# Moving the state outputs and two late loads of a hybrid recurrent layer on Trainium2

## What was changed

Five transfers of states (`o_S`, `o_m`, `o_C`, `o_h`, `o_conv`) are issued behind the last weight unit in SyncE's queue, in the same order, with the same waits. Besides `o_C` they are `o_S` (128 x 512 float32, 256 KB), `o_conv` (24 KB), `o_h` (4 KB) and `o_m` (a few bytes). The loads of `xo` and `gfb` are issued by GpSimd right behind the load of `gates`, at the mLSTM's state product (`mC`), each with a semaphore of its own. `gfb` is placed over `wm`, the mLSTM's three weight blocks, which are read for the last time by then; before, it lay over part of the buffer of `gates`.

```diff
+        wm_at = top[0]
         wm = at("wm", [P, 3, H, P])
...
-        gfb = at("gfb", [OWN, D_MODEL], t_at + up32(8 * H * (P + 1)))
+        gfb = at("gfb", [OWN, D_MODEL], wm_at)
...
-                if u == UNIT0["up", 2]:
-                    sp_.wait_ge(s("sgo"), 1)
-                    sp_.dma_start(io["o_S"], sgo[:]).then_inc(s("out"), 16)
-                    sp_.dma_start(io["o_m"], om[:]).then_inc(s("out"), 16)
-                    sp_.wait_ge(s("cno"), 1)
-                    sp_.dma_start(io["o_C"], cno[:]).then_inc(s("out"), 16)
-                    sp_.wait_ge(s("oh"), 1)
-                    sp_.dma_start(io["o_h"], oh[:]).then_inc(s("out"), 16)
-                    sp_.dma_start(io["o_conv"], oconv[:]).then_inc(s("out"), 16)
                 if u == 0:
...
                 else:
                     sp_.dma_start(raw[SLOT[u]], io["w"][u]).then_inc(s(f"ring{SLOT[u]}"), 16)
 
+            sp_.wait_ge(s("sgo"), 1)
+            sp_.dma_start(io["o_S"], sgo[:]).then_inc(s("out"), 16)
+            sp_.dma_start(io["o_m"], om[:]).then_inc(s("out"), 16)
+            sp_.wait_ge(s("cno"), 1)
+            sp_.dma_start(io["o_C"], cno[:]).then_inc(s("out"), 16)
+            sp_.wait_ge(s("oh"), 1)
+            sp_.dma_start(io["o_h"], oh[:]).then_inc(s("out"), 16)
+            sp_.dma_start(io["o_conv"], oconv[:]).then_inc(s("out"), 16)
             sp_.wait_ge(s("fco"), 2)
             sp_.dma_start(io["o_f"], of[:]).then_inc(s("out"), 16)
...
-                        dve.wait_ge(s("rows_in"), 32)
+                        dve.wait_ge(s("xo_in"), 16)
                         split(loads[:3])
...
-                        dve.wait_ge(s("rows_in"), 48)
+                        dve.wait_ge(s("gf_in"), 16)
                         v.tensor_tensor(yg, xo[:, part(0)], gfb[:, part(0)], ALU.mult).then_inc(s("yg"), 1)
...
                 pool.wait_ge(*mls("mC"))
                 pool.dma_start(gates[:], io["bgate"].partition_broadcast(OWN)).then_inc(s("rows_in"), 16)
+                pool.wait_ge(s("job"), JOBS.index(("rx", 3)) + 1)
+                pool.wait_ge(s("xnl"), KD + 1)
+                pool.dma_start(xo[:], io["xo"]).then_inc(s("xo_in"), 16)
+                pool.wait_ge(s("mtok_mm"), 4)
+                pool.dma_start(gfb[:], io["gf"].partition_broadcast(OWN)).then_inc(s("gf_in"), 16)
...
-                if what == "br" and i == 0:
-
-                    pool.wait_ge(s("job"), len(FRONT))
-                    pool.dma_start(xo[:], io["xo"]).then_inc(s("rows_in"), 16)
-                if what == "up" and i == 2:
-
-                    pool.wait_ge(s("mixed"), 6)
-                    pool.dma_start(gfb[:], io["gf"].partition_broadcast(OWN)).then_inc(s("rows_in"), 16)
```

## What the kernel has to compute

```python
proj = rmsnorm(x, norm_mix_g) @ w_in + b_in          # q, k, v, gates, mLSTM, RG-LRU inputs
o_gla, S_new = gla_chunked(...)                      # output o_S
o_m, C_new, n_new, m_new = mlstm_chunked(...)        # outputs o_C and o_m
o_r, h_new = rglru(...)                              # output o_h; the convolutions' last inputs: o_conv
mix = sum(g3[b] * (o_b @ w_branch_b) for b in range(3))
x = x + mix @ w_out                                  # x here: the core's own rows, tile xo
u = rmsnorm(x, norm_ffn_g) @ w_up
u_a, u_b = split(causal_dwconv(u))
x = x + (gelu(u_a) * u_b) @ w_down
y = rmsnorm(x, norm_f_g)                             # norm_f_g here: tile gfb
```

## Baseline

| what | value |
|---|---|
| median of 3 runs | 369.28 us |
| range of the runs | 368.53 to 408.72 us |
| profiled execution, its own time | 372.91 us |
| span of its slowest core | 371.1 us |
| spans of its 8 cores | 366.9 to 371.1 us |
| TensorE busy | 349.3 us, 94% of the span |
| VectorE, ScalarE, GpSimd busy | 67%, 58%, 38% |
| DMA | 80.86 MB, mean 218 GB/s |

### Profiler output for the unedited kernel

How to read it: one execution, slowest core, us unless ns; L and a number is a source line. 1 busy time by engine, 2 the same in 40 slices (tenths; PEclk the granted TensorE clock), 3 DMA queues, 4 the chain that set the end, 5 groups by cost and what they waited for, 6 DMA issues and landing times.

```text
span 371.1 us, 5041 instructions; the slowest of 8 cores (366.9 to 371.1 us)
## 1 busy us (share of the span) xinstructions
PE 349.3 (94%) x1786; PEld 235.4 (63%) x1786; DVE 247.1 (67%) x475; ACT 216.6 (58%) x354; POOL 139.4 (38%) x85
## 2 busy tenths in 40 slices
PE   8799998999999999999999999999999899989991
PEld 8699786698999997775464433344555455446551
DVE  1659777916458744898953892648467686769882
ACT  3843683234254624554768921447688789786952
POOL 1055620090223321571350000428458767577000
PEclk9899999989999999989999999999999999999997
DMA  7995800341122116797777599999999999999911
GB/s 176 320 269 140 315 6 2 90 138 57 58 68 104 57 58 193 263 291 252 215 243 263 190 313 290 339 335 367 286 320 336 321 335 295 328 345 332 337 42 30
DMA packets 22945, 80.86 MB, mean 218 GB/s; under 512 B 2878, under 2 KB 3150, under 8 KB 22850
## 3 DMA queue, kind: packets, MB, share of 16 engines
q1 hardware_dynamic: 22144, 77.26, 64.6%
q0 software_dynamic: 704, 3.14, 3.0%
q10 hardware_dynamic: 72, 0.14, 0.1%
HBM read 79.35 MB, written 1.19 MB: 217 GB/s over the span
## 4 chain that ended last, share of the span: by engine, by line
PE 60%; DMA 17%; DVE 12%; ACT 6%; issue 3%; SPq 1%; DVEq 0%; ACTq 0%
PE ps L557 46%; DMA raw<-w 15%; DVE wlo L473 3%; DMA xr<-x 3%; PE ps L810 2%; ACT whi L942 2%; PE ps L777 1%; DVE bcum L1408 1%; PE ps L571 1%; PE ps L707 1%; PE ps L761 1%; PE ps L585 1%; PE ps L763 1%; DVE ps L1318 1%; DVE wal L1373 1%
## 5 line engine op out<-in xcount | busy, mean ns | idle before, releaser
L473 POOL TENSOR_TENSOR wlo<-raw,whi 128x1024 fp32r<-128x1024 f32 x50 | 123.7, 2486 | 146.8 <-ACT whi L942 146.8
L942 ACT ACTIVATE whi<-raw 128x1024 fp32r<-128x1024 f32 x97 | 99.3, 1052 | 28.1 <-DMA raw<-w 22.5
L473 DVE TENSOR_TENSOR wlo<-raw,whi 128x1024 fp32r<-128x1024 f32 x47 | 74.3, 1609 | 13.6 <-ACT whi L942 12.7
L557 PE MATMUL ps<-xnh,whi 128*128 128x258 f32 x176 | 38.3, 300 | 3.7 <-DVE xnl L1284 2.3
L557 PE MATMUL ps<-xnh,wlo 128*128 128x258 f32 x176 | 36.6, 291 | 0.0
L557 PE MATMUL ps<-xnl,whi 128*128 128x258 f32 x176 | 36.4, 289 | 0.0
L557 PEld LDWEIGHTS ps<-xnh,whi 128*128 128x128 f32 x176 | 28.6, 197 | 5.1 <-DVE xnl L1284 3.6
L557 PE MATMUL ps<-whi,xn2h 128*70 128x512 f32 x66 | 30.7, 466 | 0.0
L557 PEld LDWEIGHTS ps<-xnh,wlo 128*128 128x128 f32 x176 | 28.5, 197 | 0.0
L557 PEld LDWEIGHTS ps<-xnl,whi 128*128 128x128 f32 x176 | 28.2, 196 | 0.0
L557 PE MATMUL ps<-raw,xno 128*70 128x512 f32 x64 | 28.0, 593 | 0.0
(11 more groups left out here) (358 smaller groups left out, 654.3 us busy)
## 6 DMA issues: line engine op xcount, KB each, us to landing
raw<-w SPq DMA_DIRECT2D x138, 512.0 KB, 15.7
xr<-x SPq DMA_DIRECT2D x4, 516.0 KB, 9.8
gates<-bgate POOLq DMA_DIRECT2D x1, 840.0 KB, 9.8
wm<-wm POOLq DMA_DIRECT2D x1, 768.0 KB, 5.5
o_C<-cno SPq DMA_DIRECT2D x1, 516.0 KB
raw<-w SPq DMA_DIRECT2D x2, 256.0 KB, 6.5
bd<-bd POOLq DMA_DIRECT2D x1, 512.0 KB, 6.5
con<-con SPq DMA_DIRECT2D x1, 455.5 KB, 13.4
```

The source lines that it names most:

```text
L473: eng.tensor_tensor(wlo[SLOT[u]], raw[SLOT[u]], whi[:, PLACE[u] % HS].bitcast(F32), ALU.subtract)\
L557: ins = mm(*args, **flags)
L942: func(whi[:, j % HS], raw[SLOT[u]], ACT.Copy).then_inc(s("hi"), 1)
```

## Measured

The edit saved 0.76% of the run time.

| | before | changed |
|---|---|---|
| median | 369.33 us (9 runs) | 367.27 us (9 runs) |
| ratio to before | | 0.9924, 95% interval 0.9901 to 0.9947 |
| profiled execution, its own time | 372.91 us | 365.76 us |
| spans of the 8 cores in it | 366.9 to 371.1 us | 361.4 to 364.0 us |

Ratios and means of spans leave disturbed runs out. The ratio means 0.76% of 369.3 us, 2.8 us, and its interval reaches from 2.0 to 3.7 us; the two medians as they stand differ by 2.1 us. The two profiled executions differ by 7.1 us, far more. So the traces show what changed, and the ratio says how much.

The account below looks back on a forecast made before the run. Weight stream and TensorE, close together, were taken as the bound. Of 4.2 us of transfers removed, about 3 us could return; 369.28 - 2.8 gave 366.5 us, range 364.7 to 369.2 us.

Parts of the forecast that it names:

- What bounds the stretch: Between 224 and 326 us, weight stream and TensorE bound closely together: DMA share 1.00 at 323 GB/s, TensorE busy 97.54 us.
- Which transfers cost: Five state outputs and two loads, 1,360 KB leaving the saturated stretch, take about 4.2 us there at 323 GB/s.
- Not all 4.2 us come back: TensorE idles 4.46 us in the saturated stretch, some 1.5 us of it waiting for arithmetic; about 3 us can return.
- The split into 2.5 us for the outputs and 1.7 us for the loads: Shares of the 4.2 us in the saturated stretch: 2.5 us for the state outputs, 1.7 us for xo and gfb.
- The outputs' new place is free: Beside the last down-projection, DMA engines only 0.41 busy from 346 to 364 us, the outputs cost nothing.
- The loads' new place is free: At about 157 us, DMA share 0.82, the ring holds weights ahead; 1.7 us of transfer counted as costing nothing.
- The slower case that I had named: Loads delay gate weights at 157 us by 1.7 us, late outputs add half a microsecond: about 371.5 us; no separate chance.
- The closing stretch moves unchanged: The closing stretch is TensorE work, so the end moves by the time won before it, about 3 us.

## Afterwards

### Why the prediction came out right, and which of its terms did not hold

The prediction was 366.5 us, from 369.28 us less 2.8 us; measured were 367.27 us and a ratio of 0.9924, which is 2.8 us (interval 2.0 to 3.7 us). The main cause of the gain is that 1,360 KB of other transfers no longer delay the weights in the stretch where the DMA engines are full. With 1,540 KB of useless reads put into that stretch of the changed kernel the time went back to 371.01 us, a ratio of 1.0012 to the kernel before, though every moved transfer was still at its new place.

**What bounds the stretch: held, with one link more than I had told.** I put the weight stream and TensorE close together. The DMA share is 1.00 at 323 GB/s before and at 332 GB/s after on the slowest cores. TensorE rarely waits for a weight itself: ScalarE stands at a weight that has not landed, its copy for TensorE comes behind that in its order, and TensorE waits for the copy. In the chain of the kernel before the split of a weight, the copy and TensorE's work on it follow a weight transfer of 19.80 us. That wait fell from 4.4 us to 0.2 us between the two traces on the slowest cores; in a second trace of the kernel before it was 1.2 to 2.1 us on every core, in the changed kernel's trace at most 0.7 us. As a mean of 8 cores it is 3.8 and 1.7 us in the two traces of before and 0.2 us after, and with 1,540 KB of reads put into the stretch of the changed kernel it is 1.7 us again.

**Which transfers cost: held, the price per byte only roughly.** All 1,360 KB were priced alike, at the stream's rate (4.3 us at 323 GB/s with 1,024 bytes to a KB; the 4.2 us said were slightly short). Two loads that go through GpSimd's queue are worth 1.8 us when moved alone (0.9952, 0.9920 to 0.9985), so they were in the way of weights issued by SyncE. The Trainium skill, page "DMA: Bandwidth & Descriptors", section "Issuing engines are not separate DMA queues", says that transfers started by different engines end up on the same 16 DMA engines and interleave there; the trace agrees, with a share of 1.00 while both queues were in use and the 1.8 us beside it. Reads cost too, so it is not that some of the transfers are writes: 1,540 KB of reads took the whole gain away. Whether a written byte costs more stays open: 770 KB of reads put where 800 KB of outputs had been cost 1.1 us by the ratio, the outputs there 1.0 us, but the mean span over the cores is 0.7 us longer with the outputs.

**Not all 4.2 us come back: held, but the price had a poor base.** I took TensorE's 4.46 us of idle time in the stretch, less about 1.5 us that have nothing to do with weights, as what can be won; that leaves 2.96 us, and the last step from there to 2.8 us had no reason. The 1.5 us were right for that trace: the waits for arithmetic in the window are 1.6 us, the waits for the copies 2.9 us. Another 1.5 us of waiting for copies (4.4 less 2.9) lay behind the window's end at 326 us and was not in the sum. The profiled execution that this was read from took 372.91 us, 3.6 us over the median. On the same core and window a second trace of the kernel before has 99.41 us of TensorE work in 102 us, 2.59 us idle, and the changed kernel 99.63 us. By that trace and the same 1.5 us the sum would have been a gain of 1.1 us. That the sum came to 2.8 us was thus luck: a long execution made the term large enough.

**The split into 2.5 us for the outputs and 1.7 us for the loads: missed as a sum.** Moved alone, the outputs gave 0.9923, 2.9 us, and the loads 1.8 us; together they give 2.8 us. The cost of bytes in this stretch is not a straight line. The mean span over the cores rises by 0.9 us with the first 770 KB and by 2.1 us with the next 770 KB (1.1 and 2.2 us by the ratios), where the stream's rate would give 2.4 us for either. The second 770 KB were also read at a later place, so part of that step may be the place. With 560 KB left in the stretch the time differs from the changed kernel's by nothing that the ratios show (0.9923 and 0.9924). The traces are nearly flat as well: from the last branch to the down projection 89.1, 89.4, 89.1 and 89.5 us with 0, 560, 770 and 800 KB, then 90.5 or 93.2 us with 1,360 KB and 90.7 us with 1,540 KB. The weights are not all in time with 560 to 800 KB in the stretch: TensorE's wait for the copies is then 0.6 to 0.9 us as a mean of 8 cores, against 0.2 us in the changed kernel. There what TensorE still waits for is arithmetic: 1.2 us for the mixture, 0.7 us for low parts and 0.6 us for the norm on its slowest core. Whether there is a threshold, and where, stays open.

**The outputs' new place is free: held.** They are issued by 335.4 us and the DMA engines of the slowest core move nothing from 348 to 357 us, the row output waits for its norm until 358.5 us, and from the last product to the end it takes 8.4 us in both kernels.

**The loads' new place is free: held.** From the issue of the gates' biases to the last branch's first product it takes 80.8 and 81.0 us in two traces of before and 80.9 us after (80.9, 80.9 and 81.2 us in the other three traces with the loads moved), though the DMA share there rose from 0.82 to 0.91 and the loads land after 13.0 and 14.7 us in place of 8.8 and 8.6 us. A wait of 0.4 us for a gate of the RG-LRU is new on the slowest core; the length does not show it. The slower case that I had named, with delayed gate weights, did not come.

**The closing stretch moves unchanged: nearly held.** From the down projection's first to its last product it takes 32.4 us before, in both traces, and 31.9 us after, half a microsecond that I had not counted.

Not explained: the profiled executions also differ ahead of the change. The biases' load was issued at 153.9 us and 153.5 us before and at 152.3 us after, means of 8 cores of single executions. The kernels are the same up to there, and with the other edits it lay between 152.6 and 153.4 us; no run separates this from chance. It is not small: the mean span of the second trace of before is 3.1 us longer than the changed kernel's, and 1.3 us of that lie ahead of the load, 1.4 us between the last branch and the down projection, 0.5 us in the down projection.

### What to carry to other kernels

Where a weight stream keeps the DMA engines full, other transfers in that stretch can delay weights, reads and writes and from either queue, so put outputs behind the last weight and small loads ahead of the stretch. Do not add up the halves of such a change: here 800 KB of outputs alone brought 2.9 us, 560 KB of loads alone 1.8 us, and both together 2.8 us. Before a sum is built on idle time of one trace, compare that execution's own time with the median: in the one used here, 3.6 us above it, TensorE was idle for 4.46 us of the stretch, in a second one for 2.59 us.

### What the runs showed of the hardware

With all 8 cores reading, the stream ran at a DMA share of 0.99 to 1.01 and 319 to 334 GB/s per core over 102 us, on every core of the seven traces: 319 to 333 GB/s with 0.8 MB of writes in it, 328 to 334 GB/s without. Two executions of one and the same kernel differed by 2.9 us in the 215.0 and 212.15 us behind one fixed point, with spans of 371.1 and 369.0 us on their slowest cores, so a single trace does not price a change of this size.
